# One counted loop over all expert jobs, and the token transposes moved ahead of the last step

## Chip, cores and metric

The kernel runs on 1 core of one Trainium2 chip. The metric is the device time in microseconds (us), the median of several runs. The engines are TensorE (PE; its weight loads are listed as PEld), VectorE (DVE), ScalarE (ACT), GpSimd (POOL) and SyncE (SP). The granted clock of PE is shown as a share of its full speed.

## What is computed

Two layers of a flow-matching backbone for 256 tokens of width 1024: 128 context tokens and 128 latent ones. Layer 0 is an RWKV-7 time mixing with a dense SwiGLU; layer 1 is an attention (plain for the context, a neighbourhood with cached keys for the latents) with a top-2-of-8 mixture of SwiGLU experts. The change lies in the experts:

```python
def swiglu(x, wg, wu, wd):
    return (jax.nn.silu(x @ wg) * (x @ wu)) @ wd

def top2_moe_swiglu(x, router_w, router_b, exp_wg, exp_wu, exp_wd):
    ...
    for e in range(N_EXPERTS):
        out = out + combine[:, e:e + 1] * swiglu(xt, exp_wg[e], exp_wu[e], exp_wd[e])
```

Each token counts only for its two experts. The hidden width is 2816, all is fp32.

## The kernel before

Each engine runs a program of its own, written out by hand, and the engines meet at semaphores. An engine executes in order.

**Jobs.** The router's result on DVE gives every token two rows in a table in memory (`x_rows`), 128 rows a job. Job 0 to 7 is the first 128 tokens of expert 0 to 7. An expert with more tokens gets an overflow job behind them; there are at most NOVER = 3. DVE writes the list of experts per job and the number of overflow jobs into the integer tile JOBI and signals `jobs_ready` (L1950). With these inputs nine jobs run, eight and one overflow.

**Two loops.** Each engine goes through a loop of NE = 8 jobs, then reads the number of overflow jobs from JOBI into a register (`value_load`) and goes through a second loop with the same body: PE at L1069 to L1073, ACT at L1387 to L1392, POOL at L1519 to L1524, DVE at L1975 to L1979. SP, which issues the weight loads, has job 0 written out, a loop for jobs 1 to 6, job 7 written out (L529) and a loop for the overflow jobs (L531); only for these last does it read the expert's number from JOBI (`listed`, L527).

**One job.** The 128 tokens of a job are transposed (`turn_tokens`, L926, into PSUM banks 6 and 7) and split into two fp32r parts, XHI by ACT (`tokens_high`, L1369) and XLO by DVE (`tokens_low`, L1962). The weights come in 33 loads of 1 MB into a ring of 11 slots (SP, L425); a load waits until DVE has split what was in its slot. A load holds two units of 128 x 1024. Every unit is split into HI by ACT (L1096) and LO by DVE (L1550), in a ring of NBUF = 3 units, and PE then does six matmuls with it: HI with both parts of the other operand, and LO with its high part. A job has NS = 11 steps s: four gate and up units (L884), then the two down units of the step before (L914). Between the second and the third gate unit of a step PE transposes the hidden tile of the step before (`turn_hidden`, L901). The way of a hidden tile is: Silu on ACT (L1265), the gated product on DVE (L1819), transposes on PE (L901), HHI on ACT (L1270), HLO on DVE (L1824), down products on PE.

**The end of a job.** In step 10 PE does the four gate units, the first down unit of step 9, the transposes of hidden tile 10, the transposes of the next job's tokens, the second down unit of step 9 and the two down units of step 10. Then the next job begins, which waits for XHI and XLO. ACT's order there is: HI of step 9's two down units, Silu of tile 10, HI, HHI of tile 10, HI, the two XHI copies, HI of the next job's first two units, the two copies of the job's result from PSUM (L1381), then a Silu on one column (the WARM tile, L1373) and HI of the next job's third unit. DVE's order follows ACT's. POOL loads the tokens of job j+1 into XN (L1502) when the transposes of job j are done, waits for the result's copy (`down_free`) and stores it (L1508).

Of the kernel before, what the change touches and what calls it, by code (L numbers as in the profile page):

```python
# [9 lines left out]
ALU = mybir.AluOpType  # L10
# [13 lines left out]
NS = FF // FB  # L24
NE = 8
# [4 lines left out]
NOVER = (TT * 2) // (SLOTS + 1)  # L30
NJ = NE + NOVER + 1
# [116 lines left out]
def build(nc, a):  # L148
    with ExitStack() as ctx:
# [38 lines left out]
        def con(name):  # L188
            at, w = KCON[name]
            return CON[:, at:at + w]  # L190
# [99 lines left out]
        CNT = scratch(2, 4 * NE).rearrange("p (n e) -> p n e", n=4)  # L290
        JOBE = scratch(2, NJ)
        JOBI = sb("JOBI", NJ + 1, I32)
# [129 lines left out]
        def _(sp):  # L422
# [83 lines left out]
            def job(j, e, following, first=1):  # L506

                for m in range(first, FFN_LOADS + 1):
                    sp.wait_ge(lo_ready, 2 * FFN_LOADS * j + UNITS["exp"] + 2 * (m - RING + 1))
                    e, n = (e, m) if m < FFN_LOADS else (following, 0)  # L510
                    src = a["w_exp"][e, n] if isinstance(e, int) else \
                        a["w_exp"][bass.ds(e, 1), n].rearrange("a p n -> (a p) n")
                    load("exp", m, src)
# [4 lines left out]
                    sp.wait_ge(wo_psum[1], 4)  # L518
                load("exp", m, a["w_exp"][0, m])
            job(0, 0, 1, RING)  # L520
            with sp.Fori(1, NE - 1) as j:
                job(j, j, j + 1)
            sp.wait_ge(jobs_ready, 1)

            def listed(j):

                return sp.value_load(JOBI[0:1, j], min_val=0, max_val=NE - 1)  # L527

            job(NE - 1, NE - 1, listed(slice(NE, NE + 1)))  # L529
            over = sp.value_load(JOBI[0:1, NJ:NJ + 1], min_val=0, max_val=NOVER)  # L530
            with sp.Fori(0, over) as j:  # L531
                job(j + NE, listed(bass.ds(j + NE, 1)), listed(bass.ds(j + NE + 1, 1)))
            for b in range(4):
                sp.wait_ge(x_ready, 4 * 3 + b + 1)
                sp.dma_start(a["out_x"][:, 2 * b:2 * b + 2], XT[:, 2 * b:2 * b + 2]).then_inc(y_out, 16)
# [4 lines left out]
        def _(pe):  # L540
# [381 lines left out]
            def turn_tokens(j):  # L922

                pe.wait_ge(xn_full, 16 * j + 16)
                for c in range(C):
                    last = nc.tensor.transpose(PS[6 + c // 4][:, P * (c % 4):P * (c % 4) + P], XN[:, P * c:P * c + P],  # L926
                                               IDENT)
                last.then_inc(xt_psum, 1)

            def swiglu(phase, base, j, groups):  # L930
                if phase == "exp":
                    pe.wait_ge(xhi_ready, j + 1)
                    pe.wait_ge(x_split, j + 1)
                for s in range(NS):
                    for n in range(4):
                        gate_up(phase, base, j, s, n, groups)
                        if n == 1 and s:
                            turn_hidden(base, s - 1, groups)
                    if phase == "exp" and s == 1:
                        pe.wait_ge(down_free, j + 1)  # L940
                    for f in range(2):
                        if s:
                            down(phase, base, j, s - 1, f, groups)
                        if s == NS - 1 and f == 0:
                            turn_hidden(base, s, groups)
                            if phase == "exp":
                                turn_tokens(j + 1)
                for f in range(2):
                    down(phase, base, j, NS - 1, f, groups)

# [114 lines left out]
            pe.wait_ge(down_free, 1)  # L1065
            modulation(1, 10, MOD_TILES)
            pe.wait_ge(mod_ready, 6)
            turn_tokens(0)
            with pe.Fori(0, NE) as j:  # L1069
                swiglu("exp", NS * j + NS, j, 1)  # L1070
            over = pe.value_load(JOBI[0:1, NJ:NJ + 1], min_val=0, max_val=NOVER)
            with pe.Fori(0, over) as j:
                swiglu("exp", NS * (j + NE) + NS, j + NE, 1)  # L1073
            turn_outputs(1)


# [1 line left out]
        def _(act):  # L1078
            order = Order(act, act_order)
# [8 lines left out]
            def split(phase, u, j=0):  # L1088

                at = 2 * FFN_LOADS * j + UNITS[phase] + u  # L1090
                if u % 2 == 0:
                    arrived(act, phase, u // 2, j)
                if not isinstance(at, int) or at >= NBUF:
                    act.wait_ge(hi_used, at - NBUF + 1)
                    act.wait_ge(lo_ready, at - NBUF + 1)
                fn(HI[:, u % NBUF], raw_unit(phase, u), ACT.Copy).then_inc(hi_ready, 1)  # L1096
# [268 lines left out]
            def tokens_high(j):  # L1365

                act.wait_ge(xt_psum, j + 1)
                for b in range(2):
                    last = fn(XHI[:, 4 * b:4 * b + 4, 0:SLOTS], PS[6 + b].rearrange("p (c s) -> p c s", c=4), ACT.Copy)  # L1369
                last.then_inc(xhi_ready, 1)  # L1370

            def job(j):
                fn(WARM[:, 1:2], WARM[:, 0:1], ACT.Silu)  # L1373
                swiglu("exp", NS * j + NS, j, 1)
                tokens_high(j + 1)
                for u in range(AHEAD):
                    split("exp", 2 * FFN_LOADS + u, j)
                act.wait_ge(lo_used, 2 * FFN_LOADS * (j + 1) + UNITS["exp"])
                act.wait_ge(y_free, 16 * j + 32)
                for half in range(2):  # L1380
                    last = fn(YB[:, 512 * half:512 * half + 512], PS[4 + half], ACT.Copy)  # L1381
                last.then_inc(down_free, 1)

            for u in range(AHEAD):
                split("exp", u)
            tokens_high(0)
            with act.Fori(0, NE) as j:  # L1387
                job(j)
            act.wait_ge(jobs_ready, 1)
            over = act.value_load(JOBI[0:1, NJ:NJ + 1], min_val=0, max_val=NOVER)  # L1390
            with act.Fori(0, over) as j:
                job(j + NE)  # L1392
            for g in range(G):
                act.wait_ge(pick_full[2 * g], 16)
                fn(PICK[g][:, 0], PICK[g][:, 0], ACT.Copy, scale=SHARE[:, g, 0:1]).then_inc(pick_act, 1)
# [13 lines left out]
        def _(pool):  # L1409
            order = Order(pool, pool_order)  # L1410
# [93 lines left out]
            def job(j):  # L1504
                pool.wait_ge(xt_psum, j + 1)
                tokens_in(j + 1)
                pool.wait_ge(down_free, j + 2)
                pool.dma_start(y_jobs[bass.ds(j, 1)].rearrange("a s d -> (a s) d"), YB).then_inc(y_free, 16)  # L1508
# [7 lines left out]
                                                 None).then_inc(rows_in, 16)  # L1516
            pool.wait_ge(rows_in, 16 * 2 * G)
            tokens_in(0)
            with pool.Fori(0, NE) as j:  # L1519
                job(j)  # L1520
            pool.wait_ge(jobs_ready, 1)
            over = pool.value_load(JOBI[0:1, NJ:NJ + 1], min_val=0, max_val=NOVER)
            with pool.Fori(0, over) as j:
                job(j + NE)  # L1524
            pool.wait_ge(y_free, 16 * over + 16 * (NE + 2))
            tt(ZERO[:, 0:1], ZERO[:, 0:1], ZERO[:, 0:1], ALU.add).then_inc(zero_ready, 1)
            pool.wait_ge(zero_ready, 2)
            for g in range(G):
# [7 lines left out]
        def _(dve):  # L1536
# [7 lines left out]
            def split(phase, u, j=0):  # L1544

                at = 2 * FFN_LOADS * j + UNITS[phase] + u
                dve.wait_ge(hi_ready, at + 1)
                if not isinstance(at, int) or at >= NBUF:
                    dve.wait_ge(lo_used, at - NBUF + 1)
                tt(LO[:, u % NBUF], raw_unit(phase, u), HI[:, u % NBUF].bitcast(F32), ALU.subtract)\  # L1550
                    .then_inc(lo_ready, 1)
# [370 lines left out]
            order(tt(oh2, ra, wide(R2[3]), ALU.is_equal))  # L1922
            tt(chs, oh1, oh2, ALU.add).then_inc(chosen, 1)
            nc.vector.memset(WARM, 0.0)
            order(nc.vector.memset(JOBE, 0.0))
            dve.wait_ge(place_psum, 1)


# [18 lines left out]
                order(tt(CNT[:, 3], CNT[:, 3], con("expert"), ALU.mult))  # L1947
                order(nc.vector.reduce_sum(JOBE[:, NE + k:NE + k + 1], CNT[:, 3], AX))
            nc.vector.tensor_copy(JOBI[:, 0:NJ], JOBE)
            nc.vector.tensor_copy(JOBI[:, NJ:NJ + 1], CNT[:, 1, NE - 1:NE]).then_inc(jobs_ready, 1)  # L1950

            dve.wait_ge(second_exp, 1)
            order(ts(R2[2], R2[1], 1.0, None, ALU.add))
# [4 lines left out]
            def tokens_low(j):  # L1958

                dve.wait_ge(xhi_ready, j + 1)  # L1960
                for b in range(2):
                    last = tt(XLO[:, 4 * b:4 * b + 4, 0:SLOTS], PS[6 + b].rearrange("p (c s) -> p c s", c=4),  # L1962
                              XHI[:, 4 * b:4 * b + 4, 0:SLOTS].bitcast(F32), ALU.subtract)
                last.then_inc(x_split, 1)

            def job(j):
                swiglu("exp", NS * j + NS, j, 1)
                tokens_low(j + 1)
                for u in range(AHEAD):
                    split("exp", 2 * FFN_LOADS + u, j)  # L1970

            for u in range(AHEAD):
                split("exp", u)
            tokens_low(0)
            with dve.Fori(0, NE) as j:  # L1975
                job(j)
            over = dve.value_load(JOBI[0:1, NJ:NJ + 1], min_val=0, max_val=NOVER)
            with dve.Fori(0, over) as j:
                job(j + NE)  # L1979

            for g in range(G):
                dve.wait_ge(pick_full[2 * g + 1], 16)
# [110 lines left out]
```

## Time and profile before

| what | value |
|---|---|
| median of 3 runs | 1844.7 us (1841.25 to 1848.67) |
| the profiled execution | 1847.46 us, span 1845.9 us |
| PE, busy share of the span | 92% |
| DVE, ACT, POOL | 67%, 53%, 8% |
| weight loads of the experts | 298, 1 MB each |
| expert jobs | 952 us to 1820 us of the span |

The span runs from the first to the last instruction. In the rows below times are us from its start; a name such as L884 is a line of the kernel before. "HTB" stands for the area in which XN lies, "extra" for small scratch tiles (the gated product and the Silu among them), and W for the ring of weights and the result tile behind it. A bracket [0.44 <-DVE extra L1819] says how long the engine had been idle before the instruction and what ended it. PEld runs ahead of PE. Instructions of an engine's sequencer, such as the reads of JOBI, are listed with a q (ACTq, SPq) and overlap with the engine's work.

### The profile page before, as it was taken

The numbers are of one execution on the slowest core, as the hardware profiler recorded it, in microseconds if no ns is written. First come the engines' busy times: TensorE is split into PE (matmuls) and PEld (weight loads), VectorE is DVE, ScalarE is ACT, GpSimd is POOL, SyncE is SP. The second block draws the span as 40 slices with busy tenths as digits, with TensorE's granted clock in tenths as the row PEclk, the third lists the DMA queues.
The fourth block names the chain that finished last, engine by engine and source line by source line (L and its number), as shares of the span: only waits on it lengthen the run. The fifth ranks groups of instructions, "written<-read, shape, count | busy, mean of one in ns | idle before, by whom it ended". The sixth has DMA issues, their size and how long they took to land.

```text
span 1845.9 us, 31552 instructions
## 1 busy us (share of the span) xinstructions
PE 1702.2 (92%) x11040; PEld 1362.5 (74%) x11040; DVE 1239.2 (67%) x1798; ACT 981.3 (53%) x1358; POOL 154.3 (8%) x239
## 2 busy tenths in 40 slices
PE   4989999988979998998869999999999999999995
PEld 2757777766768886897548787887878787878784
DVE  3445666666264555221349898989989898989895
ACT  1322222221144443232237887888878878887885
POOL 0133333330000000110010000000000000000000
PEclk9899999998989998998769999999999999999997
DMA  9631111025675526333739999999999999999982
GB/s 398 242 149 43 43 43 43 4 112 168 259 287 184 193 101 285 123 131 122 296 144 381 357 372 356 385 367 372 376 367 371 367 373 368 374 367 368 376 335 80
DMA packets 67336, 465.35 MB, mean 252 GB/s; under 512 B 7472, under 2 KB 8624, under 8 KB 16048
## 3 DMA queue, kind: packets, MB, share of 16 engines
q1 hardware_dynamic: 59184, 437.81, 62.1%
q0 software_dynamic: 6480, 23.60, 3.5%
q10 hardware_dynamic: 1584, 2.73, 0.4%
q8 instruction: 61, 1.00, 0.2%
q14 instruction: 27, 0.22, 0.0%
HBM read 446.28 MB, written 17.83 MB: 251 GB/s over the span
## 4 chain that ended last, share of the span: by engine, by line
PE 79%; DVE 11%; DMA 4%; ACT 3%; issue 2%; POOL 1%; DVEq 0%; ACTq 0%; POOLq 0%; SPq 0%
PE PS L884 34%; PE PS L914 17%; PE PS L634 4%; PE PS L611 3%; PE PS L982 3%; DMA MIX<-w_mod 2%; DVE LO L1550 2%; PE PS L987 2%; PE PS L901 2%; PE PS L591 1%; PE PS L575 1%; DVE MIX L1692 1%; PE PS L717 1%; PE PS L697 1%; PE PS L707 1%
## 5 line engine op out<-in xcount | busy, mean ns | idle before, releaser
L1550 DVE TENSOR_TENSOR LO<-W,HI 128x1024 fp32r<-128x1024 f32 x662 | 782.7, 1221 | 133.9 <-ACT HI L1096 87.0
L1096 ACT ACTIVATE HI<-W 128x1024 fp32r<-128x1024 f32 x662 | 686.6, 1058 | 115.3 <-PE PS L884 59.7
L884 PE MATMUL PS<-HI,XHI 128*128 128x512 f32 x968 | 392.1, 405 | 22.2 <-ACT XHI L1292 11.2
L884 PE MATMUL PS<-HI,XLO 128*128 128x512 f32 x968 | 380.8, 393 | 0.0
L884 PE MATMUL PS<-LO,XHI 128*128 128x512 f32 x968 | 294.3, 393 | 1.6 <-DVE LO L1550 0.2
L884 PEld LDWEIGHTS PS<-HI,XHI 128*128 128x128 f32 x968 | 183.1, 189 | 64.8 <-ACT HI L1096 15.4
L884 PEld LDWEIGHTS PS<-LO,XHI 128*128 128x128 f32 x968 | 181.1, 188 | 48.3 <-DVE LO L1550 9.0
L884 PEld LDWEIGHTS PS<-HI,XLO 128*128 128x128 f32 x968 | 183.5, 190 | 35.1
L914 PE MATMUL PS<-HI,HHI 128*128 128x512 f32 x484 | 189.4, 391 | 0.0
L914 PE MATMUL PS<-HI,HLO 128*128 128x512 f32 x484 | 188.4, 389 | 0.0
L914 PE MATMUL PS<-LO,HHI 128*128 128x512 f32 x484 | 145.5, 389 | 0.0
L1270 ACT ACTIVATE HHI<-PS 128x256 fp32r<-128x256 f32 (+1 forms) x110 | 44.8, 407 | 117.6 <-PE PS L901 117.6
L914 PEld LDWEIGHTS PS<-LO,HHI 128*128 128x128 f32 x484 | 90.9, 188 | 19.0
L914 PEld LDWEIGHTS PS<-HI,HHI 128*128 128x128 f32 x484 | 90.9, 188 | 18.6
L914 PEld LDWEIGHTS PS<-HI,HLO 128*128 128x128 f32 x484 | 90.9, 188 | 18.5
L1189 ACT ACTIVATE W<-PS 128x256 f32<-128x256 f32 x16 | 5.3, 381 | 134.4 <-PE PS L733 134.4
L1508 POOL DMA_DIRECT2D y_rows<-W x9 | 4.8, 537 | 857.5 <-ACT W L1381 857.5
L1824 DVE TENSOR_TENSOR HLO<-PS,HHI 128x256 fp32r<-128x256 f32 (+1 forms) x110 | 49.5, 450 | 34.3 <-ACT HHI L1270 23.7
L982 PE MATMUL PS<-HTB,W 128*128 128x256 f32 x256 | 59.4, 390 | 4.1 <-DVE HTB L1592 4.1
L634 PE MATMUL PS<-HTB,W 128*128 128x256 f32 x256 | 62.2, 390 | 0.8 <-ACT W L1173 0.8
L611 PE MATMUL PS<-HTB,W 128*128 128x256 f32 x224 | 53.9, 404 | 4.7 <-DVE HTB L1745 4.2
L717 PEld LDWEIGHTS PS<-W 64*64 64x64 f32 x1280 | 41.0, 135 | 23.2 <-issue 23.2
(295 smaller groups left out, 1989.8 us busy)
## 6 DMA issues: line engine op xcount, KB each, us to landing
W<-w_exp SPq DMA_DIRECT2D x298, 1024.0 KB, 7.1
W<-w_ffn SPq DMA_DIRECT2D x33, 1024.0 KB, 4.9
MIX<-w_mod SPq DMA_DIRECT2D x28, 1024.0 KB, 12.4
W<-w_mod SPq DMA_DIRECT2D x20, 1024.0 KB, 12.0
W<-w_rkv SPq DMA_DIRECT2D x8, 1792.0 KB, 7.3
W<-w_qkv SPq DMA_DIRECT2D x8, 1536.0 KB, 7.7
x_rows<-ZERO POOLq DMA_DIRECT2D x1, 6144.0 KB, 24.0
HTB<-x_rows POOLq DMA_DIRECT2D x10, 512.0 KB, 10.6
```

The costliest lines, as they stand in the source:

```text
L611: last = mm(PS[2 + b % 2][:, TT * half:TT * half + TT], wo_tile(l, 2 * b + half, kc), src[:, kc], start=(kc == 0), stop=(kc == C - 1))
L634: last = mm(out, w[:, n, kc], B[n][:, kc], start=(kc == 0), stop=(kc == C - 1))
L717: last = mm(PS[e][h, 256 + N * q:256 + N * q + N], left[h, q], right[h, q], start=True, stop=True)
L884: last = mm(PS[2 * (s % 2) + g], x[:, 2 * n + k, T * g:T * g + T], w[:, 512 * k:512 * k + 512], start=(n == 0 and k == 0 and i == 0 and le ...
L901: last = nc.tensor.transpose(PS[2 * (s % 2)][:, at:at + T], HM[:, g, P * f:P * f + P], IDENT)
L914: last = mm(PS[4 + 2 * g + half], h[:, s % 2, f, T * g:T * g + T], w[:, 512 * half:512 * half + 512], start=(s == 0 and f == 0 and i == 0 ...
L982: last = mm(PS[0][:, TT * n:TT * n + TT], w[:, n, kc], HT[:, kc], start=(kc == 0), stop=(kc == C - 1))
L987: last = mm(PS[1][:, P * g:P * g + P], HT[:, kc, T * g:T * g + T], w[:, 2, kc], start=(kc == 0), stop=(kc == C - 1))
L1096: fn(HI[:, u % NBUF], raw_unit(phase, u), ACT.Copy).then_inc(hi_ready, 1)
L1270: fn(HHI[:, s % 2, :, 0:width], PS[2 * (s % 2)][:, 0:2 * width].rearrange("p (f t) -> p f t", f=2), ACT.Copy).then_inc(hhi_ready, 1)
L1550: tt(LO[:, u % NBUF], raw_unit(phase, u), HI[:, u % NBUF].bitcast(F32), ALU.subtract)\
L1824: tt(HLO[:, s % 2, :, 0:width], PS[2 * (s % 2)][:, 0:2 * width].rearrange("p (f t) -> p f t", f=2), HHI[:, s % 2, :, 0:width].bitcast(F32) ...
```

## The change

The two loops of each engine become one, whose number of turns is read from JOBI before the first job's tokens; DVE now writes that number as the count of overflow jobs plus 8, and the list holds all jobs, with the expert numbers 0 to 7 in its first eight places. SP keeps job 0 written out, and reads the expert of every further job, and of the one behind it, from the list. In PE's job the transposes of the next job's tokens stand behind the down units of step 9's turn (those of step 8's hidden tile), ahead of the gate units of step 10.

```diff
--- before.py
+++ after.py
@@ -518,18 +518,15 @@
                     sp.wait_ge(wo_psum[1], 4)
                 load("exp", m, a["w_exp"][0, m])
             job(0, 0, 1, RING)
-            with sp.Fori(1, NE - 1) as j:
-                job(j, j, j + 1)
             sp.wait_ge(jobs_ready, 1)
 
             def listed(j):
 
-                return sp.value_load(JOBI[0:1, j], min_val=0, max_val=NE - 1)
-
-            job(NE - 1, NE - 1, listed(slice(NE, NE + 1)))
-            over = sp.value_load(JOBI[0:1, NJ:NJ + 1], min_val=0, max_val=NOVER)
-            with sp.Fori(0, over) as j:
-                job(j + NE, listed(bass.ds(j + NE, 1)), listed(bass.ds(j + NE + 1, 1)))
+                return sp.value_load(JOBI[0:1, bass.ds(j, 1)], min_val=0, max_val=NE - 1)
+
+            jobs = sp.value_load(JOBI[0:1, NJ:NJ + 1], min_val=NE, max_val=NE + NOVER)
+            with sp.Fori(1, jobs) as j:
+                job(j, listed(j), listed(j + 1))
             for b in range(4):
                 sp.wait_ge(x_ready, 4 * 3 + b + 1)
                 sp.dma_start(a["out_x"][:, 2 * b:2 * b + 2], XT[:, 2 * b:2 * b + 2]).then_inc(y_out, 16)
@@ -943,8 +940,8 @@
                             down(phase, base, j, s - 1, f, groups)
                         if s == NS - 1 and f == 0:
                             turn_hidden(base, s, groups)
-                            if phase == "exp":
-                                turn_tokens(j + 1)
+                    if phase == "exp" and s == NS - 2:
+                        turn_tokens(j + 1)
                 for f in range(2):
                     down(phase, base, j, NS - 1, f, groups)
 
@@ -1065,12 +1062,11 @@
             pe.wait_ge(down_free, 1)
             modulation(1, 10, MOD_TILES)
             pe.wait_ge(mod_ready, 6)
+            pe.wait_ge(jobs_ready, 1)
+            jobs = pe.value_load(JOBI[0:1, NJ:NJ + 1], min_val=NE, max_val=NE + NOVER)
             turn_tokens(0)
-            with pe.Fori(0, NE) as j:
+            with pe.Fori(0, jobs) as j:
                 swiglu("exp", NS * j + NS, j, 1)
-            over = pe.value_load(JOBI[0:1, NJ:NJ + 1], min_val=0, max_val=NOVER)
-            with pe.Fori(0, over) as j:
-                swiglu("exp", NS * (j + NE) + NS, j + NE, 1)
             turn_outputs(1)
 
 
@@ -1383,13 +1379,11 @@
 
             for u in range(AHEAD):
                 split("exp", u)
+            act.wait_ge(jobs_ready, 1)
+            jobs = act.value_load(JOBI[0:1, NJ:NJ + 1], min_val=NE, max_val=NE + NOVER)
             tokens_high(0)
-            with act.Fori(0, NE) as j:
+            with act.Fori(0, jobs) as j:
                 job(j)
-            act.wait_ge(jobs_ready, 1)
-            over = act.value_load(JOBI[0:1, NJ:NJ + 1], min_val=0, max_val=NOVER)
-            with act.Fori(0, over) as j:
-                job(j + NE)
             for g in range(G):
                 act.wait_ge(pick_full[2 * g], 16)
                 fn(PICK[g][:, 0], PICK[g][:, 0], ACT.Copy, scale=SHARE[:, g, 0:1]).then_inc(pick_act, 1)
@@ -1516,13 +1510,11 @@
                                                  None).then_inc(rows_in, 16)
             pool.wait_ge(rows_in, 16 * 2 * G)
             tokens_in(0)
-            with pool.Fori(0, NE) as j:
+            pool.wait_ge(jobs_ready, 1)
+            jobs = pool.value_load(JOBI[0:1, NJ:NJ + 1], min_val=NE, max_val=NE + NOVER)
+            with pool.Fori(0, jobs) as j:
                 job(j)
-            pool.wait_ge(jobs_ready, 1)
-            over = pool.value_load(JOBI[0:1, NJ:NJ + 1], min_val=0, max_val=NOVER)
-            with pool.Fori(0, over) as j:
-                job(j + NE)
-            pool.wait_ge(y_free, 16 * over + 16 * (NE + 2))
+            pool.wait_ge(y_free, 16 * jobs + 32)
             tt(ZERO[:, 0:1], ZERO[:, 0:1], ZERO[:, 0:1], ALU.add).then_inc(zero_ready, 1)
             pool.wait_ge(zero_ready, 2)
             for g in range(G):
@@ -1922,7 +1914,8 @@
             order(tt(oh2, ra, wide(R2[3]), ALU.is_equal))
             tt(chs, oh1, oh2, ALU.add).then_inc(chosen, 1)
             nc.vector.memset(WARM, 0.0)
-            order(nc.vector.memset(JOBE, 0.0))
+            nc.vector.memset(JOBE[:, NE:], 0.0)
+            order(nc.vector.tensor_copy(JOBE[:, 0:NE], con("expert")))
             dve.wait_ge(place_psum, 1)
 
 
@@ -1947,7 +1940,7 @@
                 order(tt(CNT[:, 3], CNT[:, 3], con("expert"), ALU.mult))
                 order(nc.vector.reduce_sum(JOBE[:, NE + k:NE + k + 1], CNT[:, 3], AX))
             nc.vector.tensor_copy(JOBI[:, 0:NJ], JOBE)
-            nc.vector.tensor_copy(JOBI[:, NJ:NJ + 1], CNT[:, 1, NE - 1:NE]).then_inc(jobs_ready, 1)
+            ts(JOBI[:, NJ:NJ + 1], CNT[:, 1, NE - 1:NE], float(NE), None, ALU.add).then_inc(jobs_ready, 1)
 
             dve.wait_ge(second_exp, 1)
             order(ts(R2[2], R2[1], 1.0, None, ALU.add))
@@ -1971,12 +1964,11 @@
 
             for u in range(AHEAD):
                 split("exp", u)
+            dve.wait_ge(jobs_ready, 1)
+            jobs = dve.value_load(JOBI[0:1, NJ:NJ + 1], min_val=NE, max_val=NE + NOVER)
             tokens_low(0)
-            with dve.Fori(0, NE) as j:
+            with dve.Fori(0, jobs) as j:
                 job(j)
-            over = dve.value_load(JOBI[0:1, NJ:NJ + 1], min_val=0, max_val=NOVER)
-            with dve.Fori(0, over) as j:
-                job(j + NE)
 
             for g in range(G):
                 dve.wait_ge(pick_full[2 * g + 1], 16)
```

## Rows read from the trace of the kernel before

**Rows 1.** Page, section 4: shares of the chain of waits, by engine

```profile
PE 79%; DVE 11%; DMA 4%; ACT 3%; issue 2%; POOL 1%; DVEq 0%; ACTq 0%; POOLq 0%; SPq 0%
```

**Rows 2.** Windows: busy us (instructions) of PE, PEld, DVE, ACT, POOL; clock, DMA share, GB/s

```profile
1434.48:1530.84 96.36, 95.00 (x427) 76.73 (x427) 86.25 (x91) 77.70 (x95) 1.07 (x2) 1.00 0.97 368
1723.56:1819.92 96.36, 96.02 (x432) 77.49 (x431) 87.35 (x92) 77.16 (x94) 1.07 (x2) 1.00 0.72 276
```

**Rows 3.** Waits, 1434.48 to 1530.84: who waited <- for whom: us, times, longest

```profile
PEld PS L884 <- ACT HI L1096: 2.0, 2, 1.4
...
PEld PS L884 <- DVE LO L1550: 1.1, 2, 0.6
...
PEld PS L901 <- DVE extra L1819: 0.4, 1, 0.4
```

**Rows 4.** Line L926, whole run: what PE waited for; who waited for it (us, times)

```profile
  DMA HTB<-x_rows: 9.1, 1
...
  ACT XHI L1369: 10.4, 1
...
  POOL HTB L1502: 8.0, 1
```

**Rows 5.** Timeline, job 5 to 6: start, us, engine, line, op, tiles, count [idle before]

```profile
1522.00 0.37 PEld L901 LDWEIGHTS PS<-CON,extra 128*128 128x128 f32 x2
...
1526.29 0.41 DVE L1819 TENSOR_TENSOR extra<-extra,PS 128x256 f32<-128x256 f32 x1
...
1526.76 0.20 PEld L901 LDWEIGHTS PS<-CON,extra 128*128 128x128 f32 x2 [0.44 <-DVE extra L1819]
...
1526.92 0.91 PEld L926 LDWEIGHTS PS<-CON,HTB 128*128 128x128 f32 x8
...
1527.80 0.19 PEld L914 LDWEIGHTS PS<-HI,HHI 128*128 128x128 f32 x1
...
1527.92 0.42 DVE L1824 TENSOR_TENSOR HLO<-PS,HHI 128x256 fp32r<-128x256 f32 x1
...
1529.07 0.19 PEld L914 LDWEIGHTS PS<-HI,HHI 128*128 128x128 f32 x1
...
1529.30 0.39 PE L914 MATMUL PS<-HI,HHI 128*128 128x512 f32 x1
...
1531.80 0.19 PEld L884 LDWEIGHTS PS<-HI,XHI 128*128 128x128 f32 x1
...
1532.30 1.09 ACT L1381 ACTIVATE W<-PS 128x512 f32<-128x512 f32 x2 [0.83 <-PE PS L914]
...
1533.41 1.28 ACT L1373 ACT_TABLE_LOAD   x1
...
1535.90 0.19 PEld L884 LDWEIGHTS PS<-HI,XHI 128*128 128x128 f32 x1 [1.42 <-ACT HI L1096]
```

**Rows 6.** Timeline, job 7 to 8, the last boundary

```profile
1724.52 0.19 PEld L884 LDWEIGHTS PS<-HI,XHI 128*128 128x128 f32 x1
...
1725.02 1.09 ACT L1381 ACTIVATE W<-PS 128x512 f32<-128x512 f32 x2 [0.83 <-PE PS L914]
...
1726.13 0.20 ACT L1373 ACTIVATE WARM<-WARM 128x1 f32<-128x1 f32 x1
...
1727.51 0.19 PEld L884 LDWEIGHTS PS<-HI,XHI 128*128 128x128 f32 x1 [0.31 <-ACT HI L1096]
```

**Rows 7.** Line L1373: instruction, count, ns min/median/max, first and last start

```profile
L1373 ACT ACT_TABLE_LOAD  x8: 1283/1283/1283, 951.1 to 1629.8; - x8
```

**Rows 8.** Line L1390: ACT's read of the count between the loops

```profile
L1390 ACTq TENSOR_LOAD <-JOBI x1: 489/489/489, 1725.2 to 1725.2; - x1
```

**Rows 9.** SyncE's waits from 950 on; its reads of the job list (L527)

```profile
SPq L425 <- DVE LO L1550: 690.0, 285, 15.0
...
L527 SPq FUSED_REGOPS  x4: 56/150/172, 1598.7 to 1696.4; - x4
L527 SPq TENSOR_LOAD <-JOBI x3: 276/278/468, 1598.2 to 1696.1; - x3
```

## The prediction

> **What bounds the kernel now.** I read the chain of waits first: TensorE (PE) carries 79% of it [rows 1]. Then I cut the expert stage into equal pieces of one job's length. A middle job takes 96.36 us, and PE is busy for 95.00 of them, at the full granted clock, 1.00 (2.4 GHz) [rows 2]. VectorE (DVE) has 86.25 us and ScalarE (ACT) 77.70. So nine jobs, some 867 us of the 1845.9, run at PE's pace, and an edit pays only as far as it closes a hole of PE's. The waits of one whole job show three kinds of hole: 2.0 us on ACT's HI copies, 1.1 on DVE's LO differences, 0.4 ahead of the hidden transposes [rows 3]. In order of time all of them lie near a job's boundary. The one that the change works next to is the 0.44 us before the transposes of the last hidden tile (L901), and the largest is 1.42 us on the third weight unit of the next job [rows 5].
>
> Who waits for the token transposes (L926)? In the whole run ACT did so once, for 10.4 us, and GpSimd (POOL) once, for 8.0 [rows 4]; both are the first set, ahead of the loop. At the nine boundaries nobody waits for them. Their products are copied by ACT only behind its last split, so they may come earlier without anything starting earlier.
>
> **The change, part by part.**
>
> *Moved transposes.* Eight transposes take PE from 1526.92 to 1527.80, 0.88 us [rows 5]. They go from the gap between the two down products of step 9 to a place five units earlier, ahead of step 10's gate and up products, where PE has no hole. They issue no DMA, and the wait in front of them (XN has landed) is met long before, since POOL issues that load at the boundary before. Work on PE stays the same; what changes is the cover that it gives.
>
> The tail goes so. All that follows the transposes of step 9's hidden tile at 1522.00 keeps its distances and moves back by 0.88: ACT passes that point in order, so its HI for step 9's down products, DVE's LO and the gated product (L1819) all hang on it. The 0.44 us hole therefore stays: L901 goes from 1526.76 to 1527.64. The down unit behind it then starts at about 1527.80, as now, because the 0.88 us that stood between them is gone. The next one wants to start at 1529.07, as now, but needs HLO (L1824). That ends at 1527.92+0.42=1528.34 now, and with 0.88 more at 1529.22; with the 0.06 us from L1819's end (1526.29+0.41) to PE's start (1526.76) it is 1529.28. So PE stops for 0.21 us where it didn't. In flow a weight load runs 0.23 us ahead of its matmul (1529.07 and 1529.30), and that lead swallows part of the stop; I take 0.1 us.
>
> Does anything further down give way? ACT copies the job's result at 1532.30, after 0.83 us of waiting for PE. Its copies of XHI and of the next two units move back by 0.88 as well, so this slack shrinks to about 0.05, and is used up but not overdrawn. The third unit of the next job hangs on that copy, the table load and one more HI, and so moves by the same 0.1. The stops that DVE's later LO may make on the first unit are ahead of the 1.42 us hole and vanish in it.
>
> So the price is 9 x 0.1 = 0.9 us. Bounds: if the cover were missed in full, 9 x 0.88 = 7.9 us; if the earlier place let the gated product be ready in time, a gain of 9 x 0.44 = 4.0. I take 0.9, near the walk above, and keep both ends.
>
> *One loop instead of two.* The second loop's set-up lies at the last boundary (job 7 to 8). There ACT's read of the count (0.49 us) [rows 8] runs in its sequencer from 1725.2, beneath the two result copies of 1725.02 to 1726.11, and ACT's next instruction starts at 1726.13 [rows 6]. Taking it away wins nothing there. But this boundary differs in another way. The table load in front of the WARM activation (L1373) ran 8 times for 9 jobs [rows 7], in each turn of the first loop and not in the one turn of the second. From the next job's first weight load to that of its third unit, a boundary with the load takes 1535.90-1531.80=4.10 us [rows 5], the one without takes 1727.51-1724.52=2.99 [rows 6]. The first loop is entered with Exp's table and comes round with Silu's, so it must load inside; the second was entered with Silu's. The single loop is entered as the first was, hence nine loads: **+1.1 us**. Bounds: 0 if the boundary hides it, 1.28 if nothing does; the two boundaries measure it directly.
>
> The row shows 1.28 us for the load and no gap behind it. The Trainium skill (ScalarE: Activation LUTs, What ACT_TABLE_LOAD costs) puts a drain of about 1380 ns beside the load, some 2.66 us for a switch. By that the ninth load would be dearer by some 1.4 us, 1848.1 in all; by the rows it is 1.1.
>
> *Reads of the count ahead of the loop.* PE, ACT, DVE and POOL now read it before the first job's tokens. PE waits 9.1 us there for the token load, ACT 10.4 and POOL 8.0 for the transposes [rows 4], DVE behind ACT. A read with its register work is under 1 us on the sequencer, so it costs nothing; without that cover it would be 0.8 us once. PE's new wait for the job list comes behind its wait for the last modulation gains, which DVE makes after the list. The extra DVE copy of the expert numbers comes in the pause in which DVE waits for PE's counts. Zero.
>
> *SyncE (SP).* It now reads two list entries in front of each of jobs 1 to 8, before the first of the job's 33 loads; behind the reads stand all weight loads. One read is 0.28 to 0.47 us plus its register work, up to 0.65 [rows 9], so 1.3 us per job. SP spends 690.0 us on 285 waits for DVE to free a slot, 2.42 us each [rows 9], so a late turn is made up by the next. Zero; without that spare 8 x 1.3 = 10.4 us, below as a rival.
>
> **The sum.** 0.9 + 1.1 = 2.0 us more. The profiled execution took 1847.46 us (span 1845.9 and 1.56 around it), so 1849.5 for one like it. It stood 2.8 above the median of the runs, 1844.7, so the forecast is 1846.7, a change of 0.1%. Half a per cent, 9.2 us, is about what a measurement of this kernel can tell from no change; this lies well inside.
>
> **The rivals.**
>
> *The weight stream falls behind (slower).* If the transfers had no spare, SP's 1.3 us per job would not be made up: 2.0 + 10.4 = 12.4 us, 1857.1. For it: a middle job's transfer engines are busy for 0.97 of the time at 368 GB/s [rows 2]. Against it: the waits of a whole job, from which [rows 3] is taken, hold none of ACT on a weight load, and a slot is refilled far ahead of its use. It decides from the point where SP's wait per load, 2.42 us, falls under the 1.3. I give 4 in 100. The Trainium skill (Perfetto Trace Analysis, Engine Utilization) gives 358 GB/s as one core's share of the memory, which would leave no spare, and some 435 GB/s as a lone core's ceiling; the trace is above the first.
>
> *The cover is missed in full.* If PE stopped behind the last hidden transposes for as long as the tokens took, 7.9 + 1.1 = 9.0 us, 1853.7. For it: the walk has margins of 0.05 us. Against: PE's next unit there has its HI and LO long since. 7 in 100.
>
> *The 0.44 us hole closes.* The gated product would have to be ready earlier against PE: 4.0 less 1.1, 1841.8. For it: transposes ahead of step 10 give ACT and DVE 0.88 us more. Against: ACT can't use it, standing in order behind the transposes of step 9's hidden tile. 6 in 100.
>
> *No table load in the merged loop.* The change then does more than it says: 8 x 1.1 = 9.0 us less, 0.9 more, 1836.6. Against: the way into the loop is the same as today. 4 in 100.
>
> *The ninth load costs twice.* If ACT stood still for as long again behind the load, 1.28 us more, 1848.0. Against it: behind the load of 1533.41, 1.28 us long, ACT goes on at once, and the two boundaries differ by 1.1 only [rows 5, 6]. 2 in 100. The drain of the Trainium skill's page would be such a case.
>
> **How the numbers follow.** The forecast keeps 77 in 100; with the runs' scatter of some 4 us either way it holds 1842 to 1851. The range reaches down to the closed hole and up to the missed cover, 1841 to 1854, and leaves out the stream and the loop without loads, 8 in 100, and a few more for scatter. Faster by over 0.5% is half of the loop without loads, which ends just short of the line: 0.02. Slower is the stream with a quarter of the missed cover: 0.06. The rest is 0.92.
>
> **What would show it.** Right: nine loads on L1373; the last boundary 4.1 us long instead of 2.99; L926 ahead of step 10 with nobody waiting for it; 0.44 us still ahead of L901; a new stop of about 0.2 us on the second-last down unit, on DVE's HLO; a middle job of 96.4 to 96.5 us. Wrong: a middle job shorter by 0.3 us or longer by 0.5, ACT waiting for weight loads, or SP's mean wait far under 2.4 us.

## The result and the profile after

The changed kernel takes **1747.45 us** (median of 4 runs, 1742.76 to 1750.83), the kernel before in the same comparison 1842.97. The ratio is 0.9475, with a 95% interval of 0.9443 to 0.9506: 5.2% faster, where 0.1% slower had been forecast. The time that has gone, 95.5 us, is near one turn of the expert loop; the parts are added up at the end of this section. One of the ten runs of the nine-turn kernel below took 2189.51 us at a granted clock of 0.734 and is left out of its ratio.

The first reading is a count. Section 5 of the pages has the group of stores of a job's result, line L1508 of the kernel before and L1502 of the changed one, and section 6 the weight loads, here of the changed kernel:

```profile
L1508 POOL DMA_DIRECT2D y_rows<-W x9 | 4.8, 537 | 857.5 <-ACT W L1381 857.5
```

```profile
L1502 POOL DMA_DIRECT2D y_rows<-W x8 | 4.3, 536 | 765.7 <-ACT W L1377 765.7
...
W<-w_exp SPq DMA_DIRECT2D x265, 1024.0 KB, 7.1
```

There were nine stores and 298 loads before; now there are eight and 265, which is 33 loads or one job less. No store of a needed result is missing: the count in the register is the number of overflow jobs plus 8, and the loop made eight turns, so the number of overflow jobs is 0. The nine jobs that the part on the kernel before counted, "eight and one overflow", were eight and one empty turn. Why, then, had the kernel before run its overflow loop once? The view of the loop's own line on PE's sequencer answers it. First line L1072 of the kernel before, whole, then line L1068 of the changed one (instruction, count, ns min/median/max, first and last start):

```profile
L1072 PEldq MOVE  x1: 29/29/29, 1723.7 to 1723.7; - x1
L1072 PEldq FUSED_REGOPS  x1: 41/41/41, 1723.8 to 1723.8; - x1
L1072 PEldq ALU_OP  x1: 32/32/32, 1817.8 to 1817.8; - x1
L1072 PEldq COMPARE_BRANCH  x1: 82/82/82, 1817.9 to 1817.9; - x1
```

```profile
...
L1068 PEldq COMPARE_BRANCH  x8: 76/208/222, 1038.2 to 1714.8; - x8
L1068 PEldq MOVE  x1: 29/29/29, 937.3 to 937.3; - x1
```

In the kernel before the loop is entered at 1723.7 with a move and no branch; its only compare-and-branch comes at 1817.9, behind the body. The second loops of the other four engines have one compare-and-branch each too, at 1789.7 to 1822.1. A loop built so would make its first turn whatever the count is; two kernels below put that to the test by changing the count. Job 8 of the kernel before multiplied an empty block of rows with the 33 loads of an expert's weights and stored a result that no token fetches. The merged loop enters with a count of 8 and makes eight turns.

The rest of the profile after is close to what was forecast. One middle job of the changed kernel, in the windows view (us, busy us and instructions of PE, PEld, DVE, ACT, POOL, clock, share of the transfer engines, GB/s), and the stretch of its tail in the timeline:

```profile
1138.36:1234.98 96.62, 95.28 (x427) 76.59 (x426) 86.22 (x90) 77.61 (x95) 1.07 (x2) 1.00 0.97 371
```

```profile
1219.90 1.03 PEld L923 LDWEIGHTS PS<-CON,HTB 128*128 128x128 f32 x8
...
1227.81 0.41 DVE L1811 TENSOR_TENSOR extra<-extra,PS 128x256 f32<-128x256 f32 x1
...
1228.27 0.20 PEld L898 LDWEIGHTS PS<-CON,extra 128*128 128x128 f32 x2 [0.45 <-DVE extra L1811]
...
1229.43 0.42 DVE L1816 TENSOR_TENSOR HLO<-PS,HHI 128x256 fp32r<-128x256 f32 x1
...
1230.08 0.19 PEld L911 LDWEIGHTS PS<-HI,HHI 128*128 128x128 f32 x1 [0.41 <-ACT HI L1092]
...
1233.22 1.09 ACT L1377 ACTIVATE W<-PS 128x512 f32<-128x512 f32 x2 [0.27 <-PE PS L911]
...
1236.82 0.19 PEld L881 LDWEIGHTS PS<-HI,XHI 128*128 128x128 f32 x1 [1.40 <-ACT HI L1092]
```

Set beside [rows 5]: the token transposes (L923) now stand ahead of step 10's gate units; the hole ahead of the hidden transposes is still there, 0.45 us; the second-last down unit, which flowed on before, stops for 0.41; the hole on the next job's third unit is unchanged at 1.40. A job is longer, 96.62 us against 96.36 [rows 2], not shorter.

The two profiled executions, 1845.9 and 1745.1 us long, differ by 100.8 us in three stretches. From the first to the last copy of a job's result the two take 770.3 and 677.1 us, 93.2 less: one turn of 95.3 (from the copy at 1725.0 to the one at 1820.3; this turn of the kernel before had no table load), less seven turns that grew by 0.3. From that copy to the end it is 25.1 and 28.1, 3.0 more: the gather of the results now waits for the last job's store to land (2.46 us of POOL's time in the trace). In the kernel before it asks for eight stores and as many more as the count says, so it waited for the eighth, long landed, and not for the empty job's. The first copy comes at 1050.5 and 1039.9, 10.6 earlier, in a stretch where the change does next to nothing; over the experiments below the same copy lies anywhere from 1040.5 to 1050.6, so this part is read as scatter between executions and builds. The turn less what the turns and the end give back is 95.3 - 2.1 - 3.0 = 90.2 us; that the medians show 95.5 is partly luck: the changed kernel measured again below came out 92.1 under the one before.

### The profile page after: what moved, and what is told of

The parts are those of the page before. It is cut to its first block, busy times and chain, and to the rows that moved or that the text cites. A ratio compares the mean times of both kernels' runs of the same rounds, so it can differ in the third digit from the quotient of the medians.

```text
span 1745.1 us, 30098 instructions
## 1 busy us (share of the span) xinstructions
PE 1601.1 (92%) x10614; PEld 1279.0 (73%) x10614; DVE 1152.8 (66%) x1709; ACT 904.3 (52%) x1265; POOL 153.2 (9%) x237
## 4 chain that ended last, share of the span: by engine, by line
PE 78%; DVE 11%; DMA 4%; ACT 3%; issue 3%; POOL 1%; ACTq 0%; DVEq 0%; POOLq 0%; SPq 0%
PE PS L881 33%; PE PS L911 17%; PE PS L631 5%; PE PS L608 3%; PE PS L979 3%; DMA MIX<-w_mod 2%; PE PS L984 2%; PE PS L898 1%; DVE MIX L1684 1%; PE PS L714 1%; PE PS L572 1%; PE PS L588 1%; PE PS L694 1%; DVE LO L1542 1%; PE PS L704 1%
## 5 line engine op out<-in xcount | busy, mean ns | idle before, releaser
L1542 DVE TENSOR_TENSOR LO<-W,HI 128x1024 fp32r<-128x1024 f32 x596 | 704.8, 1221 | 129.7 <-ACT HI L1092 88.2
L1092 ACT ACTIVATE HI<-W 128x1024 fp32r<-128x1024 f32 x596 | 617.8, 1058 | 116.5 <-PE PS L881 64.3
L881 PE MATMUL PS<-HI,XHI 128*128 128x512 f32 x880 | 357.4, 406 | 21.7 <-ACT XHI L1288 11.2
L881 PE MATMUL PS<-HI,XLO 128*128 128x512 f32 x880 | 346.5, 394 | 0.0
L881 PE MATMUL PS<-LO,XHI 128*128 128x512 f32 x880 | 267.4, 393 | 1.4 <-DVE LO L1542 0.3
L881 PEld LDWEIGHTS PS<-HI,XHI 128*128 128x128 f32 x880 | 166.6, 189 | 60.7 <-issue 14.8
L881 PEld LDWEIGHTS PS<-LO,XHI 128*128 128x128 f32 x880 | 164.6, 189 | 43.9 <-DVE LO L1542 8.1
L881 PEld LDWEIGHTS PS<-HI,XLO 128*128 128x128 f32 x880 | 167.2, 190 | 31.4
L911 PE MATMUL PS<-HI,HLO 128*128 128x512 f32 x440 | 171.5, 390 | 0.0
L1502 POOL DMA_DIRECT2D y_rows<-W x8 | 4.3, 536 | 765.7 <-ACT W L1377 765.7
L979 PEld LDWEIGHTS PS<-HTB,W 128*128 128x128 f32 x256 | 48.6, 194 | 12.9 <-issue 4.6
```

The costliest lines, as they stand in the source:

```text
L881: last = mm(PS[2 * (s % 2) + g], x[:, 2 * n + k, T * g:T * g + T], w[:, 512 * k:512 * k + 512], start=(n == 0 and k == 0 and i == 0 and le ...
L911: last = mm(PS[4 + 2 * g + half], h[:, s % 2, f, T * g:T * g + T], w[:, 512 * half:512 * half + 512], start=(s == 0 and f == 0 and i == 0 ...
L979: last = mm(PS[0][:, TT * n:TT * n + TT], w[:, n, kc], HT[:, kc], start=(kc == 0), stop=(kc == C - 1))
```

## The experiments

The theory: the kernel before ran an empty ninth turn, since its loop tests the count behind the body, and the whole gain is that turn. The main rival: the merge of the loops or the moved transposes save time for themselves.

**The merge alone.** The changed kernel with the transposes back in their old place:

```diff
                             turn_hidden(base, s, groups)
-                    if phase == "exp" and s == NS - 2:
-                        turn_tokens(j + 1)
+                            if phase == "exp":
+                                turn_tokens(j + 1)
```

> The changed kernel with the token transposes back in their old place, so the merged loop alone. Theory (an empty ninth turn has gone): eight turns of 96.4 us instead of the changed kernel's 96.65, so 2 us under the changed kernel, some 1745 us, and 5.3% under the kernel before. Rival (the moved transposes brought a good part of the gain): nearer to the kernel before, 1790 us or more.

1748.52 us (1746.17 to 1754.0), ratio to the kernel before 0.95 (0.9469 to 0.9532). The gain comes without the moved transposes. The 2 us that were expected between this kernel and the changed one can't be seen in medians (it came out 1.1 above, in another measurement); the turns below show them.

**The moved transposes alone.** The kernel before, both loops kept, the two lines moved as in the change.

> The kernel before with only the transposes moved, its two loops kept. Theory (the empty turn stays): nine turns, each some 0.3 us longer, 1843 + 2.6 = 1845 to 1846 us, no change that a measurement can tell. Rival (the moved transposes close a hole of PE's): 4 us or more under the kernel before, a job of 96.0 us or less.

1848.04 us, ratio 1.0021 (0.9997 to 1.0046), nine stores. The move by itself saves nothing, and the interval doesn't tell whether it costs anything; the turns below do.

**Nine turns of the merged loop.** The changed kernel with one more job in the count:

```diff
-            ts(JOBI[:, NJ:NJ + 1], CNT[:, 1, NE - 1:NE], float(NE), None, ALU.add).then_inc(jobs_ready, 1)
+            ts(JOBI[:, NJ:NJ + 1], CNT[:, 1, NE - 1:NE], float(NE + 1), None, ALU.add).then_inc(jobs_ready, 1)
```

> The changed kernel with its count of jobs raised by one in JOBI, so that the single loop makes a ninth turn as the kernel before did (with expert 0's weights on an empty block of rows). Theory: the whole gain goes, 1843 to 1848 us: the kernel before plus some 4 us at most (nine times 0.3 us, and 1.1 us for a ninth table load). Rival (the merged loop or the moved transposes save time for themselves): it stays well under the kernel before, 1830 us or less.

1851.09 us, ratio 1.0042 (1.0022 to 1.0062). This is the kernel that the prediction had thought it was costing: the same nine turns, both edits in. The whole gain is gone. It is somewhat dearer than expected (1843 to 1848); what that is made of is weighed below.

**No second loop.** The kernel before with the overflow loop cut out on every engine, PE's as an example:

```diff
-            over = pe.value_load(JOBI[0:1, NJ:NJ + 1], min_val=0, max_val=NOVER)
-            with pe.Fori(0, over) as j:
-                swiglu("exp", NS * (j + NE) + NS, j + NE, 1)
```

> The kernel before with the second loop left out on every engine, so no overflow job could be done; two-loop code otherwise as it was, transposes in their old place. Theory: one turn of 95.2 us goes and 2 to 3 us of waiting for the last result's store come, 1750 us. Rival (the gain came with the merge of the loops): 1840 us or so.

1752.23 us, ratio 0.9518 (0.949 to 0.9545). The gain comes without a merge, by the removal of the second loop alone.

**The count itself.** Two kernels from the one before add 2, and 1, to the number of overflow jobs that DVE writes:

```diff
-            nc.vector.tensor_copy(JOBI[:, NJ:NJ + 1], CNT[:, 1, NE - 1:NE]).then_inc(jobs_ready, 1)
+            ts(JOBI[:, NJ:NJ + 1], CNT[:, 1, NE - 1:NE], 2.0, None, ALU.add).then_inc(jobs_ready, 1)
```

> The kernel before with 2 added to the count of overflow jobs that DVE writes into JOBI, two loops kept. Theory (the count is 0, and a loop whose count is 0 still makes one turn): two turns in place of one, one job of 96.4 us more, 1842 + 96 = 1938 us, ten stores of a job's result. Rival (the count was 1 in the kernel before, so one overflow job was real): three turns, some 2034 us, eleven stores.

> The kernel before with 1 added to the count of overflow jobs, two loops kept. Theory (count 0 and count 1 make the same single turn): no change, 1842 us and nine stores of a job's result. Rival (the count was 1, and this makes it 2): one job more, 1938 us and ten stores.

With 2 added it took 1939.69 us in a single run, with 1 added 1847.54, the kernel before beside them 1841.13. Line L1508, the store of a job's result, of the kernel with 2 added:

```profile
L1508 POOL DMA_DIRECT2D y_rows<-W x10: 536/538/541, 1046.4 to 1911.1; - x10
```

and of the kernel with 1 added:

```profile
L1508 POOL DMA_DIRECT2D y_rows<-W x9: 536/536/538, 1046.7 to 1816.4; - x9
```

Ten stores and nine. So the count was 0, and 0 and 1 both make one turn. This settles the cause: had the overflow job been real, there would have been eleven and ten. The end of the run says the same. POOL's step L1526, ahead of the gather, waits for eight stores to have landed and as many more as the count says. In the kernel before it follows the last store at once, and in the one with 1 added it waits for it:

```profile
1822.61 0.20 POOL L1526 TENSOR_TENSOR ZERO<-ZERO 128x1 f32<-128x1 f32 x1
```

```profile
1819.46 0.19 POOL L1526 TENSOR_TENSOR ZERO<-ZERO 128x1 f32<-128x1 f32 x1 [2.48 <-DMA y_rows<-W]
```

The kernel with 1 added also shows how finely two kernels can be compared here. Its turns are those of the kernel before (below), and its work differs by this wait alone, yet its ratio is 1.0031 (1.0015 to 1.0046), some 5.7 us. From the last copy to the end it takes 27.3 us against 25.1, so the wait is 2.2 of them. Its turns show no source for the other 3.5, and the interval is some 3 us either way, so a ratio of 1.002 can't be put down to an edit by itself.

**The price of the move, by turns.** The copies of a job's result from PSUM (two a job, 0.5 us from the first to the second) mark every turn. Last start less first start less 0.5, divided by the turns between, gives a turn's mean length, free of the scatter elsewhere (a single profiled execution each). The line of the copies, kernel before:

```profile
L1381 ACT ACTIVATE W<-PS x18: 592/594/601, 1050.5 to 1820.8; 128x512 f32<-128x512 f32 x18
```

the changed kernel:

```profile
L1377 ACT ACTIVATE W<-PS x16: 592/596/602, 1039.9 to 1717.0; 128x512 f32<-128x512 f32 x16
```

the merge alone:

```profile
L1377 ACT ACTIVATE W<-PS x16: 591/594/600, 1041.5 to 1716.6; 128x512 f32<-128x512 f32 x16
```

nine turns of the merged loop:

```profile
L1377 ACT ACTIVATE W<-PS x18: 592/596/601, 1050.6 to 1824.2; 128x512 f32<-128x512 f32 x18
```

The changed kernel has 676.6/7 = 96.66 us a turn, the merge alone 674.6/7 = 96.37: the moved transposes cost 0.29 us a turn. The kernel before has 769.8/8 = 96.22 (one of its eight intervals is without a table load), the nine merged turns 773.1/8 = 96.64. With both loops kept the move costs as much: the moved transposes alone have their copies from 1040.5 to 1813.2, 772.2/8 = 96.53, 0.31 more than the kernel before. So the merge and the move together cost 8 x 0.42 = 3.4 us in the loop, of which 1.1 is the table load at the last boundary. Another 2.6 us lie at the end: the nine merged turns take 27.7 from the last copy to the end against 25.1, since POOL waits there for the ninth store (2.5). That makes 6.0 of the 7.7 us that 1.0042 stands for; the rest is inside the interval. The kernel with 1 added has again 96.22.

**The Silu ahead of the loop.** The forecast had named the table load in each turn. In the merged loop with the transposes in their old place, the WARM Silu is moved out:

```diff
             def job(j):
-                fn(WARM[:, 1:2], WARM[:, 0:1], ACT.Silu)
...
+            fn(WARM[:, 1:2], WARM[:, 0:1], ACT.Silu)
             tokens_high(0)
             with act.Fori(0, jobs) as j:
```

> The merged loop with the transposes in their old place, and the WARM Silu moved from inside ACT's loop to ahead of it, ahead of the first token copies. Theory (a load is placed in the loop because it is entered with Exp's table, and costs 1.1 us of PE's time at each boundary, the activation behind it 0.2 more): one table load instead of eight, seven boundaries shorter by 1.1 to 1.3 us, 8 to 9 us under the merged loop alone, 1739 to 1741 us. Rival (the load moves to the first Silu inside the loop and stays at eight): no gain, 1748 us.

1742.22 us, ratio 0.947 (0.9443 to 0.9496). The line of the Silu (L1383), and that of the copies (L1376):

```profile
L1383 ACT ACT_TABLE_LOAD  x1: 1283/1283/1283, 940.1 to 940.1; - x1
```

```profile
L1376 ACT ACTIVATE W<-PS x16: 592/594/600, 1046.5 to 1710.9; 128x512 f32<-128x512 f32 x16
```

One load for all jobs, and turns of 663.9/7 = 94.84 us, 1.53 less than with the load and the Silu inside, where 1.1 to 1.3 had been expected. To see it beside the changed kernel on one chip, and whether the move pays once the load is gone, three more ran together: the changed kernel again, this one again, and this one with the transposes moved.

> The changed kernel as it is, beside the two that follow. Theory: 1747 us, turns of 96.66 us between the result copies of two jobs.

> The merged loop with the transposes in their old place and the Silu ahead of the loop, once more, beside the changed kernel. Theory: turns of 94.84 us, 7 x 1.8 = 13 us less than the changed kernel in the loop; with the scatter of the stretch ahead of the loop 5 to 13 us less in all, some 1735 to 1742 us. Rival (the boundary's saving is given back at the end of the loop): no difference.

> The same with the transposes in their new place. Theory (the moved transposes take cover away from DVE's HLO, and that stop is on PE's path with or without the load): turns longer by 0.3 us or, without the 1.4 us hole behind it in which later lateness vanishes, up to 0.6: 95.1 to 95.4 us, 2 to 4 us more than the kernel before it in the list. Rival (the new place pays once the table load is gone): turns of 94.8 us or less.

They took 1751.03 (0.9496, 0.9474 to 0.9519), **1738.44** (0.9429, 0.9408 to 0.9449) and 1741.32 us (0.9445, 0.9416 to 0.9474). The Silu ahead of the loop, with the transposes where they were, is faster than the kernel before by 5.7% and than the changed one by 0.7%, and the intervals don't meet. With the transposes moved the line of the copies reads

```profile
L1376 ACT ACTIVATE W<-PS x16: 592/596/601, 1045.1 to 1711.3; 128x512 f32<-128x512 f32 x16
```

so 665.7/7 = 95.10 us a turn against 663.8/7 = 94.83 in the kernel beside it: the move costs 0.27 with or without the load. That is the low end of what was expected: without the table load behind it the move is no dearer.

## Why the prediction was wrong

**The step that failed** is the first one, ahead of all sums: "So nine jobs, some 867 us of the 1845.9, run at PE's pace", with the ninth taken for an overflow job that the inputs need. From it came "Taking it away wins nothing there": only the second loop's set-up was asked for its price, not its body. The runs show that the body was the price: one turn of 95.3 us, run for nothing, since the count of overflow jobs is 0. The evidence stood in the trace of the kernel before, in the loop's branch behind its body, and beside it in the problem's size: 512 choices over eight experts are 64 an expert on average, and an overflow job needs one expert with more than 128. Counted from the reference's router on these inputs, the fullest expert has 115. No rival covered it. The rival that the change does something else than it says was spent on the table load alone.

**The moved transposes.** The mechanism was right in its places and too small in one term. The 0.44 us hole stayed (0.45), nobody but the first job's copies waits for the transposes, the stop came on the second-last down unit behind HLO, ACT's slack ahead of the result copies shrank without being overdrawn (0.83 to 0.27, where 0.05 had been forecast), and behind the stop nothing more was lost (from it to the next job's third unit 6.74 us, 6.83 before). The term: a stop of 0.21 us, half swallowed, was taken as 0.1 a turn. It measured 0.41, and 0.29 a turn. HLO ends at 1229.43+0.42=1229.85 and PE's weight load starts at 1230.08, 0.23 us behind and not the 0.06 taken over from another pair; the 0.17 between them brings the stop of 0.21 to 0.38. The view names ACT's HI, which ends then too, but that HI belongs to the unit behind: the LO that DVE makes from it is done at 1231.35, and PE starts this unit's own LO products at 1231.11. So the stop is HLO's, as forecast. Why PE follows HLO by 0.23 us, in this turn as in the other seven (0.23 to 0.26), is open.

**The ninth table load.** As forecast where there are nine turns. Line L1369 of the nine merged turns:

```profile
L1369 ACT ACT_TABLE_LOAD  x9: 1283/1283/1283, 950.9 to 1728.2; - x9
```

The last boundary there is 4.03 us long, from the weight load at 1726.71 to that of the third unit at 1730.74, where 4.1 had been forecast.

The load and the Silu out of the loop save 1.53 us a turn, near the 1.1 of the load's hole and the 0.2 of the Silu; nothing in it asks for a load that stands twice as long.

**SP and the reads.** Costed at nothing, and nothing is seen. SP's waits in the changed kernel, from 940 on:

```profile
SPq L425 <- DVE LO L1542: 599.1, 252, 12.9
```

That is 2.38 us a load against 2.42 [rows 9] although SP now reads the list 14 times, and in a middle job the transfers move 371 GB/s against 368 [rows 2]. And the merge alone has turns of 96.37 us, those of the kernel before being 96.36 where they hold a table load. The stream rival falls.

**The sum for nine turns** was 2.0 us; the loop of the nine merged turns shows 3.4, nearly all of the difference in the move's term. So the prediction priced its two edits within 1.4 us in the loop and missed the 95 that the change takes out. One of its rivals has a slip: 8 x 1.1 is 8.8 and not 9.0, so the loop without loads comes to 1836.8; nothing hangs on it.

## What to carry to other kernels

Before costing an edit to a loop, ask how many turns the loop has to make and how many the trace shows, and look where its branch lies: here a loop whose compare comes behind the body made a turn on a count of zero. An optional pass with a count from the data can be merged into a loop that has at least one turn anyway, as this change did; leaving the loop out behind a branch on the count was not tried. Work that nobody waits for may still be the cover of a chain on other engines; moved away, it leaves a stop there.

## What the runs showed that was not expected

A counted loop with a count of 0 in its register made one full turn on all five engines, 95 us of it here, with no harm to the result, since the empty job wrote only rows that nobody reads. Two kernels that run the same turns differed by 0.3% in time (1.0031, 1.0015 to 1.0046), of which a wait of 2.5 us at the end is less than half, while their turns agreed to 0.01 us: for a tenth of a per cent the turn's length in the profile is the better measure.
